# A list of weights, a convolution and a row ring rearranged in a two-block transformer kernel

### What does this kernel compute?

```python
def swiglu(x, w1, w3, w2):
    return (jax.nn.silu(x @ w1) * (x @ w3)) @ w2
...
def conformer_conv(h, w1, b1, dw_w, dw_b, ln_g, ln_b, w2, b2):
    u = h @ w1 + b1
    a, g = jnp.split(u, 2, axis=-1)
    u = a * jax.nn.sigmoid(g)
    u = lax.conv_general_dilated(
        u, dw_w[:, None, :], window_strides=(1,), padding=[(CONV_WIDTH - 1, 0)],
        dimension_numbers=('NWC', 'WIO', 'NWC'), feature_group_count=D_MODEL) + dw_b
    u = jax.nn.silu(layernorm(u, ln_g, ln_b))
    return u @ w2 + b2
...
def peer(h, wq, sk1, sk2, u_tab, v_tab):
...
        q = (xc @ wq).reshape(PEER_CHUNK, PEER_HEADS, 2, PEER_HALF)
        s1 = jnp.einsum('chd,kd->chk', q[:, :, 0], sk1)
        s2 = jnp.einsum('chd,kd->chk', q[:, :, 1], sk2)
        v1, i1 = lax.top_k(s1, PEER_TOPK)
        v2, i2 = lax.top_k(s2, PEER_TOPK)
...
        u = u_tab[expert]
        v = v_tab[expert]
        act = jax.nn.gelu(jnp.einsum('cd,chkd->chk', xc, u), approximate=False)
        return jnp.einsum('chk,chkd->cd', gate * act, v)
```

### What was edited?

Four parts. (1) The two hybrid layers are written out instead of looped, and one list of weight tiles covers them and the stages behind them up to the expert stream, so that the ring is never emptied between. (2) The input product and the taps of the first 144 tokens go in one stage, by channel blocks of 128: TensorE computes both halves of a block's product and then the taps of the block before, VectorE gates a block and takes 22 taps of it in two sums (even and odd), ScalarE makes the sigmoid and nine diagonals for a block. The product for the other 128 tokens is computed in the first query stage, after that stage's own product, from the same weights loaded again; its gate is applied at the start of the expert stream. The subkeys' transposes and the loads of some vectors move to earlier stages. (3) u rows and v rows share one ring of 20 buffers, filled and freed in the order of use. (4) The meta tokens' v rows are added by four matmuls of 256 columns at the four tile positions, instead of two of 512 at one.

```diff
 GROUP = 32
-U_AHEAD, V_AHEAD, W_AHEAD = 8, 12, 4
+META_COLS = D // 4
+ROWS_AHEAD, W_AHEAD = 20, 4
...
-CONV_ON_PE, CONV_DIAGS = 10, 16
+CONV_ON_PE, CONV_DIAGS = 9, 12
...
+def hybrid_tiles(ins):
+
+    tiles = []
+    for layer in range(DEPTH):
+        of = lambda name: ins[name][layer:layer + 1]
+        tiles += ffn_tiles(of("ffn1_w1"), of("ffn1_w3"), of("ffn1_w2")) + column_tiles(of("w_in"), D_IN)
+        tiles += column_tiles(of("w_out"), D) + ffn_tiles(of("ffn2_w1"), of("ffn2_w3"), of("ffn2_w2"))
+    return tiles
...
 def hybrid_layers(core, C, ps, ins, x, xT, gv, small):
 
     nc = core.nc
-    first_turn = core.turn
-    with nc.Fori(0, DEPTH) as layer, ExitStack() as mem:
-        of = lambda name: ins[name][bass.ds(layer, 1)]
-        ring = mem.enter_context(core.memory("ring", [P, RING, TILE], F32))
-        core.new_stream(
-            ffn_tiles(of("ffn1_w1"), of("ffn1_w3"), of("ffn1_w2")) + column_tiles(of("w_in"), D_IN)
-            + column_tiles(of("w_out"), D) + ffn_tiles(of("ffn2_w1"), of("ffn2_w3"), of("ffn2_w2")), ring)
+    for layer in range(DEPTH):
+        def of(name, layer=layer):
+            return ins[name][layer:layer + 1]
...
-        if core.turn != first_turn:
-
-            with core.stage():
-                pass
...
-        self.rows = sb("gathered_rows", [P, (U_AHEAD + V_AHEAD) * D])
-        self.ubuf = carve(self.rows, 0, U_AHEAD, D)
-        self.vbuf = carve(self.rows, U_AHEAD * D, V_AHEAD, D)
-        self.ring = carve(self.rows, 0, RING, TILE)
+        rows = sb("gathered_rows", [P, ROWS_AHEAD * D])
+        self.rows = carve(rows, 0, ROWS_AHEAD, D)
+        self.ring = carve(rows, 0, RING, TILE)
         self.wring = sb("weight_rows", [P, W_AHEAD, D])
+        self.gate1 = self.wring[:, W_AHEAD - 1, :].rearrange("p (c n) -> p c n", c=DC)
         self.lanes = sb("weight_columns", [P, (P + 1) * GROUP])
...
+def pw1_tiles(ins):
+
+    return [[columns(ins["a_pw1_w"], c0, 512)] for c0 in (0, D, 512, D + 512)]
+
...
+    odd = carve(w, 6336, 2, FIRST)
+    diag = carve(w, 6624, CONV_DIAGS, P)
+    sk = m.wring[:, 0, 0:2 * DEPTH * P].rearrange("p (a n) -> p a n", n=P)
...
+        for layer in range(DEPTH):
+            for i, name in enumerate(("f_subkey1", "f_subkey2")):
+                sp.dma_start(sk[:, 2 * layer + i, :], ins[name][layer]).then_inc(loaded, 16)
+
+    norm_stage(core, C, "rms", x, m.xn, xT, gv, range_tiles(3), AT, EPS, small, ps, load_vectors, 272, scr=m.lanes)
...
         def _(sp):
-            core.loads(sp, 0)
+            sp.dma_start(gv[:, 0, :], row(ins["f_norm_g"][0:1])).then_inc(rows_loaded, 16)
+            sp.dma_start(gv[:, 1, :], row(ins["a_pw2_b"])).then_inc(rows_loaded, 16)
+            core.loads(sp, 4)
+            sp.wait_ge(rows_loaded, 32)
 
         @block.tensor
         def _(pe):
-
-            pe.transpose(ps[:, 0, 0:7 * DC], vec_rows, C["ident"][0:7 * DC, 0:7 * DC])
+            pe.transpose(ps[:, 6, 0:7 * DC], vec_rows, C["ident"][0:7 * DC, 0:7 * DC])
             for c in range(DC):
-                mm = pe.transpose(ps[:, 1, c * CONV:(c + 1) * CONV], dw_rows[:, c * P:(c + 1) * P], C["ident"][0:CONV, 0:CONV])
+                pe.transpose(ps[:, 7, c * CONV:(c + 1) * CONV], dw_rows[:, c * P:(c + 1) * P], C["ident"][0:CONV, 0:CONV])
+            for i in range(2 * DEPTH):
+                mm = pe.transpose(ps[:, 5, i * P:(i + 1) * P], sk[:, i, :], C["ident"])
             mm.then_inc(laid, 1)
+
+            def taps(c):
+                pe.wait_ge(glu, c + 1)
+                if c == 0:
+                    pe.wait_ge(taken, 3)
+                if c >= 2:
+                    pe.wait_ge(joined, c - 1)
+                for k in range(CONV_ON_PE):
+                    n = c * CONV_ON_PE + k
+                    pe.wait_ge(diagonal, n + 1)
+                    pe.matmul(ps[:, 4 + c % 2, 0:FIRST], diag[:, n % CONV_DIAGS, :], u[:, c, k:k + FIRST], start=(k == 0),
+                              stop=(k == CONV_ON_PE - 1)).then_inc(diagonal_used, 1)
+
+            for c in range(DC):
+                if c >= 2:
+                    pe.wait_ge(glu, c - 1)
+                for kind in (1, 0):
+                    wt = core.arrived(pe, c // 4 * 2 + kind)[:, 0:TILE].rearrange("p (c n) -> p c n", c=DC)
+                    for k in range(DC):
+                        mm = pe.matmul(ps[:, c % 2 * 2 + kind, 0:FIRST], wt[:, k, c % 4 * P:c % 4 * P + P], xT[:, k, 0:FIRST],
+                                       start=(k == 0), stop=(k == DC - 1))
+                        if c == 4 and kind and k == 0:
+                            mm.then_inc(core.used, 2)
+                    mm.then_inc(ready, 1)
+                if c:
+                    taps(c - 1)
+            taps(DC - 1)
+            pe.wait_ge(ready, 2 * DC)
+            pe.sem_inc(core.used, 2)
+
+            for c in range(DC):
+                pe.wait_ge(joined, c + 1)
+                mm = pe.matmul(ps[:, 6, 0:FIRST], C["ones"], v[:, c, :], start=(c == 0), stop=(c == DC - 1))
+            mm.then_inc(summed, 1)
+            pe.wait_ge(squared, 1)
+            for c in range(DC):
+                mm = pe.matmul(ps[:, 7, 0:FIRST], C["ones"], g[:, c, :], start=(c == 0), stop=(c == DC - 1))
+            mm.then_inc(var_done, 1)
 
         @block.scalar
+            act.wait_ge(taken, 3)
+            for c in range(DC):
+                act.wait_ge(ready, 2 * c + 1)
+                act.activation(g[:, c, :], ps[:, c % 2 * 2 + 1, 0:FIRST], ACT.Sigmoid, bias=b1[:, DC + c:DC + c + 1]).then_inc(gated, 1)
+                for k in range(CONV_ON_PE):
+                    n = c * CONV_ON_PE + k
+                    if n >= CONV_DIAGS:
+                        act.wait_ge(diagonal_used, n - CONV_DIAGS + 1)
+                    act.activation(diag[:, n % CONV_DIAGS, :], C["ident"], ACT.Copy, scale=dw[:, c, k:k + 1]).then_inc(diagonal, 1)
+            act.wait_ge(centred, 1)
+            act.activation(g, v, ACT.Square).then_inc(squared, 1)
+            act.wait_ge(var_scaled, 1)
...
+            dve.tensor_copy(m.skT.rearrange("p l a k -> p (l a k)"), ps[:, 5, :]).then_inc(taken, 1)
...
-            dve.wait_ge(taken, 4)
-
-    def evacuate(eng, c, bank):
-        if c < DC:
-            return nc.vector.tensor_scalar(u[:, c, CONV - 1:], bank, b1[:, c:c + 1], None, ALU.add)
-        return nc.scalar.activation(g[:, c - DC, :], bank, ACT.Sigmoid, bias=b1[:, c:c + 1])
-
-    channel_product_stage(core, xT, L, 2 * D, ps, evacuate, lambda c: "v" if c < DC else "s")
...
+            def join(c):
+                dve.wait_ge(diagonal_used, CONV_ON_PE * (c + 1))
+                link(dve.tensor_tensor(odd[:, c % 2, :], odd[:, c % 2, :], ps[:, 4 + c % 2, 0:FIRST], ALU.add))
+                dve.tensor_tensor(v[:, c, :], v[:, c, :], odd[:, c % 2, :], ALU.add).then_inc(joined, 1)
...
             for c in range(DC):
+                dve.wait_ge(gated, c + 1)
+                dve.wait_ge(ready, 2 * c + 2)
+                dve.scalar_tensor_tensor(u[:, c, CONV - 1:CONV - 1 + FIRST], ps[:, c % 2 * 2, 0:FIRST], b1[:, c:c + 1], g[:, c, :],
+                                         ALU.add, ALU.mult).then_inc(glu, 1)
+                if c:
+                    join(c - 1)
+                dve.wait_ge(glu, c + 1)
                 for k in range(CONV_ON_PE, CONV):
-                    for c in range(c0, c0 + 4):
-                        src = u[:, c, k:k + FIRST]
-                        if k == CONV_ON_PE:
-                            ins_ = dve.tensor_scalar(v[:, c, :], src, dw[:, c, k:k + 1], vec[:, 0, c:c + 1], ALU.mult, ALU.add)
-                        else:
-                            dve.wait_ge(tapped, n - 3)
-                            ins_ = dve.scalar_tensor_tensor(v[:, c, :], src, dw[:, c, k:k + 1], v[:, c, :], ALU.mult, ALU.add)
-                        ins_.then_inc(tapped, 1)
-                        n += 1
-                for c in range(c0, c0 + 4):
-                    dve.wait_ge(tapped, n - 3 + c - c0)
-                    dve.wait_ge(convolved, c + 1)
-                    dve.tensor_tensor(v[:, c, :], v[:, c, :], ps[:, c, 0:FIRST], ALU.add).then_inc(joined, 1)
+                    src, tap = u[:, c, k:k + FIRST], dw[:, c, k:k + 1]
+                    acc = odd[:, c % 2, :] if (k - CONV_ON_PE) % 2 else v[:, c, :]
+                    if k == CONV_ON_PE:
+                        ins_ = dve.tensor_scalar(acc, src, tap, vec[:, 0, c:c + 1], ALU.mult, ALU.add)
+                    elif k == CONV_ON_PE + 1:
+                        ins_ = dve.tensor_scalar(acc, src, tap, None, ALU.mult)
+                    else:
+                        dve.wait_ge(tapped, n - 1)
+                        ins_ = dve.scalar_tensor_tensor(acc, src, tap, acc, ALU.mult, ALU.add)
+                    ins_.then_inc(tapped, 1)
+                    n += 1
+                dve.wait_ge(tapped, n)
+            join(DC - 1)
...
-    with core.stage() as (block, signal):
-        turned, copied = signal(2)
-
...
```

(155 more changed lines are left out.)

129 lines of the change are left out of this document (32 added, 97 removed).

### What does the profiler show before the change?

The page is one execution under the profiler, slowest core; times in us unless marked ns, Lnnn a source line. Parts: engine busy times, 40 slices in busy tenths (PEclk is TensorE's granted clock), DMA queues, the critical chain, the costliest instruction groups (busy, mean ns, idle before and its releaser), DMA issues. The chain is left out here.

```text
span 3495.3 us, 28172 instructions
## 1 busy us (share of the span) xinstructions
PE 2288.5 (65%) x10251; PEld 1442.2 (41%) x10251; DVE 1357.4 (39%) x3230; ACT 446.2 (13%) x1229; POOL 1089.8 (31%) x1060
## 2 busy tenths in 40 slices
PE   6998578996998578997674337438077332760055
PEld 6843466845853467845454314112024110340011
DVE  0001641001001641001638963546824867268900
ACT  0000230000000240001315310000020001200000
POOL 0000000000000000000003775666775757657775
PEclk9999569997999579997787769769589675895567
DMA  6443204425443204414124999979999999998998
GB/s 206 150 151 118 47 19 133 155 74 181 145 149 126 47 23 139 157 60 172 37 71 195 409 407 409 379 294 394 362 409 409 345 389 369 409 404 329 409 410 354
DMA packets 315646, 825.30 MB, mean 236 GB/s; under 512 B 32665, under 2 KB 127570, under 8 KB 315505
## 3 DMA queue, kind: packets, MB, share of 16 engines
q0 software_dynamic: 152064, 553.72, 40.6%
q1 hardware_dynamic: 163440, 269.74, 22.6%
HBM read 821.73 MB, written 1.05 MB: 235 GB/s over the span
## 5 line engine op out<-in xcount | busy, mean ns | idle before, releaser
L1768 POOL DMA_INDIRECT arena<-in_f_u,arena x528 | 582.6, 1103 | 2125.1 <-POOLq L162 1879.4
L1913 DVE CUSTOM_DVE_ANT_0 arena<-arena 128x1024 f32<-128x1024 f32 x528 | 642.1, 1225 | 139.1 <-DMA arena<-in_f_u,arena 124.5
L271 PE MATMUL ps<-xT,arena 128*128 128x256 f32 x2816 | 617.8, 383 | 36.0 <-DMA arena<-in_ffn_w 33.7
L1775 POOL DMA_INDIRECT arena<-in_f_v,arena x528 | 506.9, 960 | 262.8 <-issue 143.2
L271 PEld LDWEIGHTS ps<-xT,arena 128*128 128x128 f32 x2816 | 541.2, 192 | 112.4 <-DMA arena<-in_ffn_w 34.3
L2314 PE MATMUL ps<-arena 128*32 128x512 f32 x2112 | 362.8, 776 | 233.3 <-DMA arena<-in_f_v,arena 233.2
L282 PE MATMUL ps<-arena 128*128 128x512 f32 x704 | 302.8, 592 | 0.0
L301 DVE TENSOR_TENSOR arena<-arena,ps 128x256 f32<-128x256 f32 x88 | 37.0, 421 | 642.0 <-ACT arena L295 642.0
L2314 PEld LDWEIGHTS ps<-arena 128*32 128x32 f32 x2112 | 79.5, 126 | 456.9 <-issue 455.6
L424 PE MATMUL ps<-arena,xT 128*128 128x512 f32 (+2 forms) x512 | 227.0, 606 | 10.6 <-PEq L162 10.6
L2302 PE MATMUL ps<-const_ident,arena 128*128 128x128 f32 x4 | 1.8, 446 | 339.8 <-DVE arena L1923 339.8
(11 more groups left out here) (315 smaller groups left out, 2152.2 us busy)
## 6 DMA issues: line engine op xcount, KB each, us to landing
arena<-in_ffn_w SPq DMA_DIRECT2D x92, 1024.0 KB, 7.8
arena<-in_ffn_w SPq DMA_DIRECT2D x20, 2048.0 KB, 7.9
arena<-in_f_wq SPq DMA_DIRECT2D x48, 512.0 KB, 7.9
arena<-in_w_in SPq DMA_DIRECT2D x8, 2048.0 KB, 7.8
arena<-in_w_kv SPq DMA_DIRECT2D x32, 512.0 KB, 8.2
arena<-in_a_pw_w SPq DMA_DIRECT2D x6, 2048.0 KB, 15.9
arena<-in_f_u,arena POOLq DMA_INDIRECT x528, 7.1
arena<-in_f_v,arena POOLq DMA_INDIRECT x528, 7.9
```

Of the source, the lines that this page charges most:

```text
L271: mm = nc.tensor.matmul(ps[:, 4 + f % 4, j * S:(j + 1) * S], w[:, c, f % 2 * P:f % 2 * P + P], xT[:, c, 0:S], start=(c == 0), stop=(c == D ...
L1768: pool.indirect_dma_start(m.ubuf[:, n % U_AHEAD, :], None, u_table, at).then_inc(u_full[n % U_AHEAD], 16)
L1775: pool.indirect_dma_start(m.vbuf[:, n % V_AHEAD, :], None, v_table, at).then_inc(v_full[n % V_AHEAD], 16)
L1913: dve.tensor_tensor_reduce(m.ubuf[:, n % U_AHEAD, :], m.ubuf[:, n % U_AHEAD, :], m.xn[:, job.tile, :], 1.0, 0.0, ALU.mult, ALU.add, m.acts ...
```

### How long did it take before?

| | |
|---|---|
| time, median of 3 runs (lowest to highest) | 3487.79 us (3482.9 to 3503.89) |
| the profiled execution, its span | 3497.1 us, 3495.3 us |
| busy: TensorE, VectorE, ScalarE, GpSimd | 65%, 39%, 13%, 31% of the span |
| moved by DMA | 825.30 MB, mean 236 GB/s |
| hybrid layers | 0 to about 1582 us |
| convolution and first query stages | about 1582 to 1879 us |
| expert stream | about 1879 to 3495 us |

### Did it help?

New time over old: 0.9612, so faster.

The kernel after takes 3358.76 us (median of four runs, 3354.42 to 3360.43) against 3494.1 us for the kernel before in the same rounds: a ratio of 0.9612, with a 95% interval of 0.9577 to 0.9647. The forecast was 3387 us.

What follows compares the result with a forecast made beforehand. No engine bounds the kernel throughout: layers wait for TensorE, convolution and first query stage for TensorE and VectorE in turn, the stream for row transfers. 17 + 48 + 8 - 2 + 30 = 101 us gives 3387 us, range 3350 to 3425.

Steps and rivals of the forecast that it cites:

- The layer boundary gives 17 us: Start of the second hybrid layer: TensorE's 19.34 us wait for ffn weights shrinks to about 2 us; gain 17 us.
- The convolution gives 48 us, with TensorE at 7.5 us per channel block and VectorE at 7.3: Convolution stage: product and taps go on together, eight blocks in 60 us, ending near 1686 instead of 1734 us.
- The gains of the query norm are loaded early: 8 us, less 2 for the longer load list: Query norm: 5.33 us wait and 3 us subkey stage go, gain 8 us; four loads before the first norm cost 2.
- The deeper ring gives 30 us of the stream: Expert stream: full transfer rate would return 21 + 16 and some 10 us; slow GpSimd issues leave 30 us.
- the dips: Expert stream: stretches below the saturated 409 GB/s, taken as the stream's losses; full rate returns 21 + 16 and some 10 us.
- the one behind the meta rows: Stream, 2300 to 2340 us at 197 GB/s, GpSimd waiting for VectorE behind serial matmuls; full rate would return 21 us.
- the other dips: Expert stream, at other job starts: full transfer rate would give back some 10 us.
- the dip at the last job's start: Stream, 3140 to 3180 us at 249 GB/s, GpSimd waiting for VectorE behind a routing's second half; full rate returns 16 us.
- this brake: Expert stream: GpSimd's issues slow down beside a busy VectorE, so only 30 us of gain is taken.
- The meta rows' quarters close the gap behind them: Stream behind the meta rows' serial matmuls: full rate would return 21 us, counted within the 30 us.
- The layers themselves stay as they are: Inside the two hybrid layers, apart from their boundary: change of 0 us forecast.
- The strongest way to the other side: Convolution at TensorE's lower clock doubles its 60 us; deeper ring loses its gain holding weight rows back 65 us: 3510 us.

### Why was the prediction right, and where its sizes were off?

The kernel went from 3494.1 to 3358.8 us, 135 us less, where 101 were forecast. The main causes are two: the expert stream's row transfers, with 20 rows in flight whatever their kind, take 47 us less (with the ring divided again into 8 and 12 buffers, and all else as in the kernel after, the stream took 1603 us instead of 1560, and the kernel 0.970 instead of 0.961 of the time before), and the convolution takes 50 us less (130 to 79 us). The layer boundary adds 19 us and the stages between some 9. The first layer ended 10 us earlier, which is mostly chance.

1. *The layer boundary gives 17 us.* The size was right, 19.3 us; the cause was right in part. The forecast put the whole wait down to the empty ring. With a new list of weights put back at the boundary alone, it cost 13.0 us again, TensorE waiting 13.65 us for the first tile. The other 6 us are left for the turn of the loop, which the forecast did not count; no run shows them by themselves.

2. *The convolution gives 48 us, with TensorE at 7.5 us per channel block and VectorE at 7.3.* The sum was right, 50.3 us, but the pacing engine was not. The 0.149 us per half matmul were read from a window of the expert stream, 1900 to 1940 us in the kernel before, in which ScalarE, which makes the diagonals, was busy 40.00 of 40 us and made 134 of them: 0.30 us each, two half matmuls. They were ScalarE's pace. In the new stage a product half matmul takes 0.1275 us (4.08 / 32), TensorE needs 6.1 us per block, and VectorE with 7.01 us sets the time. That the sum came out within 3 us is in part luck: eight blocks took 56 us where 60 were forecast and what follows them 15 instead of 18, but 8 us instead of 3 passed before the first gate. A duration read from a window is a bound of the operation only if its engine waits for nobody there. With both kinds of work in the same stage but one after the other the stretch took 25 us more: half of the gain is overlap, and the other half is about the part of the product that moved. That part runs on TensorE under the first routing and cost nothing there: from the clearing of the weight columns to the first dot product it took 105.8 us before and 105.3 after.

3. *The gains of the query norm are loaded early: 8 us, less 2 for the longer load list.* Measured 5.5 us there: VectorE's wait before the norm's reciprocal fell from 5.33 us to 1.37, which ScalarE ends now, and not to nothing as forecast; the stage of the subkeys, which is gone, gave another 2.4. In the norms ahead 2.7 us were gained, not 2 lost; why is not shown (a new list of weights began there before and doesn't any more).

4. *The deeper ring gives 30 us of the stream.* The direction was right, and this term was the mis-sized one: 47 us. The forecast went by the dips, stretches in which the transfers run below their full rate: 21 us for the one behind the meta rows, 16 for the one at the last job's start and 10 for all others, less 17 for GpSimd's slow issues beside a busy VectorE. That the first three add up to the measured 47 is luck, for they came out as 15, nothing and some 38 (lost time, counted against the full rate of 409.5 GB/s; the last job as a whole lost 5 us more). Three steps failed.

   First, the other dips. Between 2860 and 2940 us, and in like stretches, the transfers of the kernel before ran at 351 GB/s only because GpSimd's issues came slowly and nothing was queued: 27 issues in 40 us, the median row landing 6.2 us after its issue. With 20 rows in flight the same pace of issues (28 in 40 us, from 2730 us on) kept 410 GB/s, from rows queued before, which landed after 18.1 us. In layer 1's first job the lost time fell from 27.0 to 5.5 us; with the ring divided again it was 33.6.

   Second, the dip at the last job's start was to give 16 us. It gave nothing: from the last v issue of the job before to its own, the last job takes 357 us instead of 349. More rows in flight mean more rows that have landed when VectorE comes back from the routing, so VectorE takes them back to back for longer: 37 of the last job's dots start within 1.16 us of the one before, against 9 in the kernel before and 11 with the ring divided again. While it does, GpSimd is held up: one issue per two dots (2.29 us instead of 1.24), so that the transfers, after the lead is used up, run at 274 GB/s. With a wait for each dot's end put in before the next, which costs a dot 0.12 us, the issues kept step, the dip vanished and the kernel took 3330.1 us against 3363.9 for the kernel after beside it.

   Third, the forecast had named this brake but sized it by a guess, 17 us. The run with the wait puts it at 34 us in the kernel after: by lost time 18 in the last job, 10 in the job behind the meta rows and 6 in layer 1's first job.

   The Trainium skill bears on this: "SBUF — State Buffer", section "SBUF: two separate sides", says that VectorE and GpSimd share one pair of SBUF ports that an instruction locks as a whole, that a VectorE instruction with two SBUF inputs takes it only against a GpSimd operation that reads SBUF, and that a transfer issued by GpSimd can starve, because GpSimd can't write its descriptors, while VectorE runs an operation in a 2-port mode. The trace agrees that the engines block each other: an issue of 0.94 us becomes 1.99 us beside back-to-back dots with two SBUF inputs, and single ones last 8.56 us in the kernel before (2313.85 us) and 18.84 us in the kernel after with the meta rows added by two matmuls of 512 columns at one position. These two are longer than a dot of 1.22 us, so the wait does not end with one instruction of VectorE. Which of the two conditions holds here, and so whether the ports are the cause, no run shows; that back-to-back dots are, the run with the wait does.

5. *The meta rows' quarters close the gap behind them.* They were counted within the 30 us. Without them, but with the shared ring, the ratio was 0.961 as with them, and the trace's stream 6 to 16 us longer than in four traces with the quarters, which the timing doesn't separate from chance. The trace does show what they do. Of the 100 us from the first u issue behind the meta rows, 26 were lost in the kernel before, 13 with the quarters and the ring divided, 19 with the shared ring and no quarters, and 11 with both: each part eases this dip alone, and the quarters bring some 8 us on top of the ring.

6. *The layers themselves stay as they are.* The first layer ended 10.1 us earlier, unforeseen. Seven traces of the same first-layer program end it between 771.6 and 778.2 us, and the one of before at 783.7; the second layer's part from gate to end took 736.3 us in the loop and 732.4 to 740.3 us written out. 8 of the 10 us arise between 384 and 518 us; from 380 to 500 us TensorE's granted clock averages 0.59 of full speed before and 0.60 to 0.66 in the seven traces of the program written out: a group of 32 short matmuls of 64 columns took 6.93 us before, with the granted clock at 0.5 of full speed throughout, and 4.23 after. It took 6.93 us in two of the seven traces too, those whose first layer ended latest, at 776.1 and 778.2 us. So the larger part is chance of the granted clock. Whether some 2 to 5 us belong to the loop stays open, since only one trace of the loop exists.

The strongest way to the other side, that TensorE would run the mixed convolution at the lower clock, did not come: from 1580 to 1636 us the granted clock was 0.97 with TensorE busy 49.5 of 56 us.

### What carries over to other kernels?

A ring shared by two kinds of transfers used in a fixed order keeps all its buffers in flight at every change of kind; two rings of fixed size idle by turns. When two stages each leave one engine idle, cost the merged stage by the slower engine per block, and look whether the rows that give the engine's rate come from a stretch where it really set the pace. And when a queue fed by GpSimd runs below its rate, compare the length of its issues with what VectorE does at that moment, before adding more buffers: here one wait per dot product was worth 34 us, about what the shared ring was worth (30 us by the ratios, 43 by the traces).

### What did the runs show of the hardware that was not expected?

- Beside VectorE dot products of 128x1024 float32 with two SBUF inputs, back to back at 1.145 us, GpSimd's indirect issues took 1.99 us instead of 0.94, in step with every second dot; behind the meta rows one issue that met the start of such a run was held until its end (8.56 us, 9.57 us, 18.84 us in three kernels). Why one issue is held for a whole run there, while each of those at the last job's start is let in after two dots, stays open. A gap of some 0.12 us between dots was enough to let nearly every issue through, at 0.96 us each; 27 of 528 still took more than 1.5 us, against 83 without the gap.
- The same program part, with the same inputs, took 771.6 to 778.2 us in seven traces. Differences of that size between two single traces show nothing.
